# Half of V's value products in three one-pass parts, with a part of the sums kept in PSUM

## The edit

- Of V's two tiles in each step, the first (`e` = 0) is split like U: ScalarE copies it into `v_hi` (rounded), VectorE subtracts into `v_lo`; the weights `w` of that half are split in the same way into `w_hi` and `w_lo`. Three one-pass products take the place of each float32 product of that half. The second half stays in float32.
- The dense tokens' columns lie in two chunks, of 320 and 256. The 320-wide sums are still added by VectorE to `y_sum` in each group, now from two banks in turn; the 256-wide sums stay in PSUM banks 4 to 7 through the whole loop and are read once at the end. `add_up` so runs four times a step, not eight. The scores now use two banks in turn.
- At the loop's start, the rows of U for the first and second step and the first rows of V are loaded earlier, the larger store of the last coefficients is issued by SyncE in one piece (before, by ScalarE in two), and the buffer for the sparse sums is no longer cleared: the first row of a tile is written by a multiplication.
- At the end, GpSimd adds the first three sparse tiles to x, and the turning back of the dense sums is interleaved with the last values in another order of tiles.

The core of the diff:

```diff
             def values(g, wp, m, first=False):
-                d, (c0, nb, width) = m // 2, DCHUNKS[m % 2]
-                if not (first and m < 4):
-                    pe.wait_ge(s("y_added"), 16 * g + m - 3)
-                for n in range(4):
-                    r, e = 2 * wp + n // 2, n % 2
-                    ow = 2304 * wp + 1152 * (n // 2) + ND * e + 64 * c0
-                    last = mm(ps[4 + m % 4][:, 0:width], seg(v_in_buf, 2048 * r + 1024 * e + P * d, P),
-                              seg(w_in_buf, ow, width), start=n == 0, stop=n == 3)
+                d, q, (c0, nb, width) = m // 2, m % 2, DCHUNKS[m % 2]
+                if q == 0:
+                    out, begin = ps[2 + d % 2][:, 0:width], True
+                    if not (first and d < 2):
+                        pe.wait_ge(s("y_added"), 8 * g + d - 1)
+                else:
+                    out, begin = ps[4 + d // 2][:, width * (d % 2):width * (d % 2) + width], first and d % 2 == 0
+                for r in (2 * wp, 2 * wp + 1):
+                    for i, (v, w) in enumerate(((v_hi, w_hi), (v_lo, w_hi), (v_hi, w_lo))):
+                        mm(out, v[r][:, P * d:P * d + P], w[r][:, 64 * c0:64 * c0 + width],
+                           start=begin and r % 2 == 0 and i == 0, stop=False, skip_group_check=True)
+                for r in (2 * wp, 2 * wp + 1):
+                    last = mm(out, v_row_buf(r)[:, 1024 + P * d:1024 + P * d + P],
+                              seg(w_in_buf, 1152 * r + ND + 64 * c0, width), start=False, stop=r % 2 == 1,
+                              skip_group_check=True)
                 last.then_inc(s("v_bank_full"), 1)
...
             def scores(t, j, first=False, b0=0):
...
-                    pe.wait_ge(s("s_gelu"), 4 * t + j - 3)
+                    pe.wait_ge(s("s_gelu"), 4 * t + j - 1)
...
+            def v_first(t, r, half):                                   # ScalarE
+                act.wait_ge(s(f"v_in{r}"), 4 * (t - r) + 16)
+                nc.scalar.copy(v_hi[r][:, :], v_row_buf(r)[:, 0:1024]).then_inc(s("v_hi_ready"), 1)
+
+            def w_first(t, r, q):                                      # ScalarE
+                c0, nb, width = DCHUNKS[q]
+                act.wait_ge(s("w_weighed"), 4 * t + q + 1)
+                nc.scalar.copy(w_hi[r][:, 64 * c0:64 * c0 + width],
+                               seg(w_in_buf, 1152 * r + 64 * c0, width)).then_inc(s("w_hi_ready"), 1)
...
+            def w_rest(k, r, q):                                       # VectorE
+                c0, nb, width = DCHUNKS[q]
+                dve.wait_ge(s("w_hi_ready"), 8 * k + 2 * r + q + 1)
+                tt(w_lo[r][:, 64 * c0:64 * c0 + width], seg(w_in_buf, 1152 * r + 64 * c0, width),
+                   w_hi[r][:, 64 * c0:64 * c0 + width].bitcast(F32), ALU.subtract).then_inc(s("w_lo_ready"), 1)
+
+            def v_rest(t, r):                                          # VectorE
+                dve.wait_ge(s("v_hi_ready"), t + 1)
+                tt(v_lo[r][:, :], v_row_buf(r)[:, 0:1024], v_hi[r][:, :].bitcast(F32),
+                   ALU.subtract).then_inc(s("v_lo_ready"), 1)
...
             def dve_step(k, r, early=False, last=False, new_tile=False):
...
+                    if j > 1:
+                        w_rest(k, r, j - 2)
                     for n in range(2):
                         p = 2 * j + n
                         dot(t, u, p)
-                        add_up(g, 8 * u + p, early)
-                        add_row(t - 1, 1 - u, p)
+                        if n == 0:
+                            add_up(g, 4 * u + j, early)
+                        add_row(t - 1, 1 - u, p, new_tile)
+                    if u and j in (1, 2):
+                        v_rest(t + j - 2, r + j - 2)
                     if j == 0:
                         u_rest(t, 1)
...
             act.wait_ge(s("c_moved"), 16 * NB)
             store_last(0, 2, "coef_first")
-            store_last(36, 64, "coef_upper")
-            store_last(2, 36, "coef_rest")
-            u_first(1, 0)
-            act.wait_ge(s("coef_upper"), 16)
+            act.wait_ge(s("s_bank_full"), 2)
+            u_first(1, 0, U1P)
+            act.wait_ge(s("coef_out1"), 16 * (NB // 2))
```

More of the change, by code:

```diff
@@ L56 @@
 NLINK = 20
+BACK = {4: 0, 5: 2, 6: 4, 7: 6, 8: 0}
+LAST = (0, 1, 2, 4, 5, 3, 6, 7, 8)
 NCAND = 4 * 16 + 12 * 4
@@ L133, in trunk @@
         u_hi, u_lo = rounded("u_hi", UH, 2048), rounded("u_lo", UR, 2048)
+        v_hi = [rounded(f"v_hi{r}", VH012 + 1024 * r if r < 3 else VH3, 1024) for r in range(4)]
+        v_lo = [rounded(f"v_lo{r}", (V01 if r < 2 else V23) + 2048 * (r % 2), 1024) for r in range(4)]
+        w_hi = [rounded(f"w_hi{r}", WH + ND * ((r + 2) % 4), ND) for r in range(4)]
+        w_lo = [rounded(f"w_lo{r}", WR + 1152 * r, ND) for r in range(4)]
         yl_hi, yl_lo = rounded("yl_hi", YLH, 4352), rounded("yl_lo", YL, 4352)
@@ L212, in slot, with v_row_buf, y_tile, y_full @@
             return seg(ring_buf, 1024 * n, 1024)
+        def v_row_buf(r):
+            return seg(v_bufs[r // 2], 2048 * (r % 2), 2048)
+        def y_tile(t):
+            return y_rows[:, :] if t == 0 else seg(h_rows, 1024 * (t - 1), 1024)
+        def y_full(d):
+            return ar(YF[d // 4] + ND * (d % 4), ND)
+        def last_coefs(t0, t1):
+            return (coef[t0:t1, :, NB - 1, :, :].rearrange("g p e n -> p g (e n)"),
+                    ar(CB + P * t0, P * (t1 - t0)).rearrange("p (g n) -> p g n", n=P))
         S = {}
@@ L455, in _ @@
             for e in range(2):
-                load(seg(u_in_buf, 1024 * e, 1024), A["ut"][e], f"u_in{e}")
+                load(seg(u_in_buf, 1024 * e, 1024), A["ut"][e], f"ut_in{e}")
+            table_stored(sp, 0)
+            for e in range(2):
+                load(ar(U1P + 1024 * e, 1024), A["ut"][2 + e], f"u_in{e}")
+            for t in range(2):
+                load(v_row_buf(t), A["vt"][t], f"v_in{t}")
             with sp.Fori(0, NB // 2) as i:
@@ L481, in load_step @@
                 load_v(t, r)
+                if r % 2:
+                    load_u(t, 1)
             sp.wait_ge(s("coef_out0"), 16 * (NB // 2))
@@ L487, in _ @@
                 load_c(t, t)
-            for e in range(2):
-                load_u(1, e)
-                load_v(e, e)
+            sp.wait_ge(s("c_moved"), 16 * NB)
+            sp.dma_start(*last_coefs(2, 64)).then_inc(s("coef_rest"), 16)
             load_u(2, 0)
             sp.wait_ge(s("w_weighed"), 4)
-            sp.wait_ge(s("coef_upper"), 16)
             sp.wait_ge(s("coef_rest"), 16)
@@ L509, in _ @@
             load(seg(x1_buf, 8192, 1024, DSEQ), x1d[0:DSEQ, 8192:9216], "v_in0")
[L510 to L514, removed]
+            for i, t in enumerate(LAST):
+                sp.wait_ge(s("y_ready"), i + 1)
+                if t < 8:
+                    sp.dma_start(O["yp"][:, t, :], seg(x1_buf, 1024 * t, 1024)).then_inc(s("y_out"), 16)
+                else:
+                    sp.dma_start(O["ys"], seg(x1_buf, 8192, 1024, DSEQ)).then_inc(s("y_out"), 16)
             sp.wait_ge(s("y_out"), 16 * 9)
@@ L623, in _ @@
                         v_row(g - 1, p)
+            pool.wait_ge(s("g2_out"), 32)
+            pool.wait_ge(s("x1_back"), 16)
+            for t in range(NS - 1):
+                pool.wait_ge(s("v_rows_done"), P * (t + 1))
+                x = seg(x1_buf, 1024 * t, 1024)
+                nc.gpsimd.tensor_tensor(y_tile(t), y_tile(t), g2_buf[:, :], ALU.mult).then_inc(s("x2_first"), 1)
+                pool.wait_ge(s("x2_first"), 2 * t + 1)
+                nc.gpsimd.tensor_tensor(x, y_tile(t), x, ALU.add).then_inc(s("x2_first"), 1)
         @block.tensor
@@ L1014, in _, with turn_back @@
             pe.wait_ge(s("w_weighed"), 4 * 64)
[L1015 to L1019, removed]
+            pe.wait_ge(s("v_lo_ready"), 64)
+            pe.wait_ge(s("w_lo_ready"), 2 * 64)
+            def turn_back(t):
                 c0, n = cols(t)
-                if t >= NS + 4:
-                    pe.wait_ge(s("x2_done"), t - 3)
                 for d in range(8):
-                    last = nc.tensor.transpose(ps[2 * (t % 4) + d // 4][0:n, P * (d % 4):P * (d % 4) + P],
-                                               seg(y_sum_buf, ND * d + c0 - NSC, n), ident[:, :])
+                    last = nc.tensor.transpose(ps[BACK[t] + d // 4][0:n, P * (d % 4):P * (d % 4) + P],
+                                               y_full(d)[:, c0 - NSC:c0 - NSC + n], ident[:, :])
                 last.then_inc(s("yT_full"), 1)
+            for d in range(8):
+                values(31, 1, 2 * d)
+            for d in range(8):
+                values(31, 1, 2 * d + 1)
+                if d == 3:
+                    pe.wait_ge(s("s_gelu"), 4 * 64)
+                    pe.wait_ge(s("y_scaled"), 8)
+                    turn_back(4)
+                if d == 5:
+                    pe.wait_ge(s("y_added"), 8 * 32)
+                    turn_back(5)
```

(130 more changed lines are left out.)

80 lines of the change are left out of this document (32 added, 48 removed).

## The program it belongs to

```python
act  = gelu(einsum("nd,nhkd->nhk", xb, u_tab[eidx]))   # 1024-long dot products
coef = gate * act
y    = einsum("nhk,nhkd->nd", coef, v_tab[eidx])       # weighted sum of rows of V
...
x = x + g2 * y ;  out = rmsnorm(x, norm_f)
```

## The kernel as it stood

| | us |
|---|---|
| time, median of 3 runs | 3094.97 (3094.22 to 3095.96) |
| the profiled execution's own time | 3102.25 |
| its span in the trace | 3100.5 |
| TensorE busy | 2908.3 (94%) |
| VectorE busy | 2553.9 (82%) |
| GpSimd busy | 1507.5 (49%) |
| ScalarE busy | 811.0 (26%) |
| chain that ended last, by engine | TensorE 82%, VectorE 8%, ScalarE 5% |

### Profiler output for the unedited kernel

How to read it: one execution, slowest core, us unless ns; L and a number is a source line. 1 busy time by engine, 2 the same in 40 slices (tenths; PEclk the granted TensorE clock), 3 DMA queues, 4 the chain that set the end, 5 groups by cost and what they waited for, 6 DMA issues and landing times.

```text
span 3100.5 us, 46585 instructions
## 1 busy us (share of the span) xinstructions
PE 2908.3 (94%) x15724; PEld 2361.7 (76%) x15724; DVE 2553.9 (82%) x5723; ACT 811.0 (26%) x1592; POOL 1507.5 (49%) x1211
## 2 busy tenths in 40 slices
PE   7999799999997677699999999999999999999997
PEld 3566268677775567588888888888888888888886
DVE  6481355478999998699999999999999999999998
ACT  3213230344445798111111111111111111111112
POOL 0000000046675001566677667767676766677662
PEclk8999889999998799799999999999999999999998
DMA  5102730699998367999999999999999999999996
GB/s 209 27 33 43 253 124 31 222 339 323 340 329 335 93 193 241 372 395 389 392 394 392 390 389 398 391 392 387 400 387 394 387 397 390 390 391 394 389 393 250
DMA packets 326544, 959.32 MB, mean 309 GB/s; under 512 B 37264, under 2 KB 119232, under 8 KB 313104
## 3 DMA queue, kind: packets, MB, share of 16 engines
q0 software_dynamic: 147456, 536.94, 44.2%
q1 hardware_dynamic: 158208, 412.59, 36.9%
q10 hardware_dynamic: 20784, 8.67, 1.1%
HBM read 841.10 MB, written 116.85 MB: 309 GB/s over the span
## 4 chain that ended last, share of the span: by engine, by line
PE 82%; DVE 8%; ACT 5%; issue 2%; DMA 1%; ACTq 1%; POOL 0%; DVEq 0%; SPq 0%
PE ps L986 32%; PE ps L975 26%; PE ps L869 6%; PE ps L728 4%; PE ps L852 2%; ACT arena L1280 2%; PE ps L678 2%; ACT arena L1297 2%; PE ps L826 2%; PE ps L835 2%; DVE arena L1385 2%; PE ps L769 2%; DVE arena L1779 1%; PE ps L805 1%; DVE arena L1774 1%
## 5 line engine op out<-in xcount | busy, mean ns | idle before, releaser
L986 PE MATMUL ps<-w,v_rows 128*128 128x320 f32 (+1 forms) x4096 | 1033.6, 405 | 0.0
L986 PEld LDWEIGHTS ps<-w,v_rows 128*128 128x128 f32 x4096 | 763.1, 190 | 203.2
L599 POOL DMA_INDIRECT ring<-in_vt,arena x512 | 701.8, 1371 | 287.4 <-DVE y_rows L1941 193.3
L599 POOL DMA_INDIRECT ring<-u_table,arena x512 | 562.0, 1098 | 456.3 <-DVE ring L1927 218.3
L975 PE MATMUL ps<-h_hi,u_hi 128*128 128x320 f32 (+1 forms) x2048 | 654.1, 319 | 32.3 <-DVE u_lo L1385 30.5
L1941 DVE SCALAR_TENSOR_TENSOR y_rows<-ring,s5c,y_rows 128x1024 f32<-128x1024 f32 x512 | 652.2, 1274 | 2.2 <-DMA ring<-in_vt,arena 2.0
L1927 DVE SCALAR_TENSOR_TENSOR ring<-ring,h_rows 128x1024 f32<-128x1024 f32 x512 | 623.1, 1217 | 18.7 <-DMA ring<-u_table,arena 12.0
L975 PE MATMUL ps<-h_hi,u_lo 128*128 128x320 f32 (+1 forms) x2048 | 607.8, 297 | 0.0
L975 PE MATMUL ps<-h_lo,u_hi 128*128 128x320 f32 (+1 forms) x2048 | 607.7, 297 | 0.0
L1319 ACT ACTIVATE w<-ps 128x320 f32<-128x320 f32 (+1 forms) x256 | 104.6, 410 | 1234.7 <-PE ps L975 1232.5
L975 PEld LDWEIGHTS ps<-h_hi,u_hi 128*128 128x128 f32 x2048 | 390.3, 191 | 39.3 <-DVE u_lo L1385 30.9
(11 more groups left out here) (261 smaller groups left out, 3080.4 us busy)
## 6 DMA issues: line engine op xcount, KB each, us to landing
u_turn<-in_ut SPq DMA_DIRECT2D x128, 512.0 KB, 5.6
u_table<-u_turn SPq DMA_DIRECT2D x128, 512.0 KB, 4.3
u_raw<-in_ut SPq DMA_DIRECT2D x128, 512.0 KB, 6.8
v_rows<-in_vt SPq DMA_DIRECT2D x64, 1024.0 KB, 9.3
c_raw<-coef_dram SPq DMA_DIRECT2D x64, 576.0 KB, 8.8
coef_dram<-arena SPq DMA_DIRECT2D x8, 4096.0 KB, 15.9
arena<-in_w_ada SPq DMA_DIRECT2D x24, 1024.0 KB, 7.5
arena<-in_xp SPq DMA_DIRECT2D x2, 4096.0 KB, 12.6
```

Source lines behind the costliest of these rows:

```text
L599: nc.gpsimd.indirect_dma_start(out=slot(n), out_offset=None, in_=table, in_offset=bass.IndirectOffsetOnAxis(ap=uvi[:, at:at + 1], axis=0)) ...
L986: last = mm(ps[4 + m % 4][:, 0:width], seg(v_in_buf, 2048 * r + 1024 * e + P * d, P), seg(w_in_buf, ow, width), start=n == 0, stop=n == 3)
```

## Measured

Faster: a run takes 1.8% less time than it did.

The changed kernel takes 3040.39 us (median of 4 runs, 3034.94 to 3041.58), against 3095.47 us (4 runs, 3094.22 to 3099.57) for the kernel before: a ratio of 0.9816, 95% interval 0.9805 to 0.9828, so 55.1 us less. The profiled execution after has a span of 3033.2 us, and that of before 3100.5 us. These two lie 67.3 us apart, more than the medians, because the profiled run of before was a long one (3102.25 us) and that of after a short one (3034.94 us).

A forecast was written before the change was run, and what follows sets the result against it. The prediction took TensorE, without a gap in the steady loop, to bound the kernel. 3095 - 75 (loop) - 15 (start) - 5 (end) = 3000, plus 5 for small waits: 3005 us, range 2980 to 3052.

The forecast's parts named there:

- The loop's size: Steady loop: TensorE's step falls from 28.28 to about 26.9 us; counted as 1.2 us a step, 75 us over 62 steps.
- small waits: VectorE and DMA waits, for which the forecast added 5 us to the time.
- switches between the two kinds of product: TensorE in the loop: more switches may cost part of the step's saving, so only 1.2 us a step was counted.
- VectorE: Loop: its work rises from 25.8 to 26.3 us a step, just under TensorE, 98% busy; called the tight point.
- The DMA ceiling: Loop: if 391 GB/s is the ceiling, gathers come late and steps take about 28.7 us: 3120 us; slower got 0.08.
- partial limit near 400 GB/s: Loop's transfers: a milder DMA limit would give about 3045 us; no chance of its own given.
- harder rival: Loop: the 391 GB/s ceiling, steps of about 28.7 us, no gain at the start, 3120 us; slower got 0.08.
- The start: Loop's start: ScalarE no longer issues two large stores before the second step's weights; 15 us counted of 22.64 us.
- The end: Kernel's end: with sums that wait in PSUM, a gain of perhaps 5 us.

## Afterwards

### Why the prediction was right, and where it was not

The main cause of the measured 55 us is TensorE's shorter work in the loop, as forecast. The prediction said that TensorE had no gap there, that twelve one-pass products would replace four float32 ones and cut a block of values from 3.88 to 3.54 us, and a step from 28.28 to 26.9 us. The trace after shows blocks of 3.53 us and 26.9 us for a step without gaps. With the float32 products put back and all else as changed, the kernel took 3103.4 us: 63.0 us more than the changed kernel, and 0.28% more than the kernel before. So the rest of the change brought no gain by itself. It may still be needed: with the four 256-wide additions that now stay in PSUM, VectorE would need about 28 us a step (26.3 + 4 x 0.418, an estimate from the two traces), more than the 27.1 us that a step takes now. No run put them back alone.

- **The loop's size** was forecast as 1.2 us a step, 75 us over 62 steps, less 5 us for small waits. The loop measured 68.8 us shorter, about 27.1 us a step. The size was right, its parts in part by luck. Without gaps a step of 26.9 us would have saved 84 us over 62 steps. The forecast kept back some 14 us of this for switches between the two kinds of product and for small waits; the blocks show no cost of switches (3.53 us measured, 3.54 us summed), and the 15 us that were lost went to a floor at 27.1 us that it had not priced, the transfers' rate.
- **VectorE** was forecast at 26.3 us a step and measured at 26.3 (387.69 busy us in 14.75 steps). That this leaves it just under TensorE was right, too, but it is not what holds the loop at 27.1 us.
- **The DMA ceiling** was named as the strongest way to end slower, and 391 GB/s with a share of 1.00 was held not to be a ceiling. That was right: the changed loop moves 408 GB/s. But for this loop a ceiling there is, just above. Cutting a third of the new products left the time at 3040.7 us. Cutting 544 KB of loads a step on top of that gave 3001.1 us, while taking 0.9 us a step from VectorE on top of it gave 3036.5 us. The forecast's own rival of a partial limit near 400 GB/s, at about 3045 us, came nearest to this, and the measured 3040.4 us lies nearer to it than to 3005. (The 28.7 us a step of the harder rival follow from no row: at 391 GB/s the bytes of a step take the 28.28 us that they took before.) The forecast did not know how near the floor was: with a third of the new products less, some 2.1 us of TensorE's work a step, the time did not move. GB/s over 1800 to 2600 us of the changed kernel, in 40 equal slices, shows the ceiling as a plateau:

```profile
GB/s 410 385 412 407 411 406 382 413 410 410 411 410 411 411 412 411 410 411 411 410 411 411 385 406 406 394 412 409 411 411 410 411 411 411 412 405 387 413 410 411
```

  The kernel before varied from 375 to 411 over 1800 to 2700 us, with shares of 1.00 to 1.01 in the windows of that stretch, and already reached the plateau's height in its highest slice, but not more:

```profile
GB/s 402 395 382 403 386 397 394 380 391 390 403 384 398 387 395 397 384 375 411 396 392 390 378 406 393 393 388 384 390 403 390 390 384 400 395 390 387 395 379 409
```

  The Trainium skill ("DMA: Bandwidth & Descriptors", Specifications) gives 435 GB/s as the ceiling of the fabric. The plateau at 410 to 413 GB/s is consistent with that as an upper bound and lies some 5% under it.

- **The start** was forecast to give 15 us, because 22.64 us of the chain lay in ScalarE's issue of the stores of the last coefficients. It gave 1.9 us (the first two steps took 60.6 us and then 58.7 us). The step that failed is taking the wait on the chain for the limit: the third step's coefficients still cannot be loaded before the store of the last ones has landed. In the changed kernel the load of U's rows stood behind that store in SyncE's queue (36.85 us of the chain), so the wait had moved from ScalarE's queue to SyncE's. With the store moved to ScalarE's queue the third step began 14.5 us sooner and then waited 11.3 us for its coefficients, whose load was issued only when the store had landed; the time was 3037.0 us, within the spread of the changed kernel's runs.

- **The end** was forecast to give 5 us and cost 8.8 us (61.5 to 70.3 us). The forecast saw the sums that wait in PSUM, but not that VectorE, in its fixed order, would now take a gathered row after each of the last additions, with those gathers late beside the loads of x (12.1 and 16.9 us to land, and waits of 2.6 and 5.4 us), nor that GpSimd's sums would run beside VectorE's rows, which then took 2.88 to 3.00 in place of 1.28 us. With the three tiles' sums back on VectorE and the last rows behind the first additions, the end took 60.9 us and the kernel 3028.1 us, 12.3 us less. The same gathers were as late there (11.7 and 15.8 us), but nothing waited for them; how much of the time is the order's and how much the engine's, no run shows. The Trainium skill ("GPSIMD Engine Reference", Key points) says that GpSimd shares its SBUF interfaces with VectorE and contends with VectorE's instructions that have two inputs in SBUF; VectorE's rows of 3.00 us, which have two, and GpSimd's sums of up to 3.37 us in the same stretch agree with that.

So the total was 35 us short of the forecast gain (3040 for 3005): 13 us at the start and 14 us at the end. The loop's shortfall is about 1 us. The rest, some 7 us, no stretch of the two traces shows: the runs of the changed kernel spread over 6.6 us, and the profiled one was the shortest, 5.5 us under the median, while that of the kernel before was 6.8 us over its median.

### What to carry to other kernels

Where an engine runs without a gap, the saving of a replacement can be read from what a row of instructions adds to the chain (0.133 us for a one-pass product, 0.485 us for a float32 one here), but work out for each other engine and for the bytes how far the next floor lies: here VectorE at 26.3 and the transfers at 27.1 us stood right beside TensorE's 26.9. A wait that a change takes off the chain is worth only the distance to the next wait on the same data, so look up what the next consumer still needs. At the end of a kernel, put work that waits for transfers behind work that does not, and look twice before giving elementwise work to GpSimd while VectorE runs work with two inputs in SBUF on the path: here the rows of the two took turns.

### What the runs showed that was not expected

A DMA share of 1.00 says little about the room left: it stood at 1.00 with 380 and at 1.01 with 396 GB/s in windows of the loop before, and at 1.02 where the rate was at its plateau of 410 to 413 GB/s. VectorE's weighted rows and GpSimd's two-input sums did not share the time evenly but took turns: a row of 1.28 us took 2.88 to 3.00 us and ended 1.08 to 1.09 us after the sum that had started before it; a sum of 2.37 us took 3.25 to 3.37 us and ended 2.23 to 2.25 us after the row that had started before it. TensorE, with a third of the new products taken away, showed a granted clock of 0.98 in place of 1.00 and no change in time.
